# Feed-forward weights used unsplit as fp32 moving operands, 64-token products in two column tiles

**Profiler page.** How to read it: one execution, slowest core, us unless ns; L and a number is a source line. 1 busy time by engine, 2 the same in 40 slices (tenths; PEclk the granted TensorE clock), 3 DMA queues, 4 the chain that set the end, 5 groups by cost and what they waited for, 6 DMA issues and landing times.

```text
span 791.1 us, 9920 instructions; the slowest of 8 cores (781.3 to 791.1 us)
## 1 busy us (share of the span) xinstructions
PE 684.5 (87%) x3421; PEld 513.2 (65%) x3421; DVE 543.4 (69%) x1021; ACT 408.0 (52%) x673; POOL 29.7 (4%) x22
## 2 busy tenths in 40 slices
PE   0488776788998999999999998999979898987985
PEld 0367665666776777777888886787545455565664
DVE  2687566585755655445676458663997779899996
ACT  3773343623334234443214858353866676697771
POOL 0000002410000000000000221000000000000000
PEclk9998887897999999999999999999989999999898
DMA  8995534101011011011014536527783779999950
GB/s 244 337 327 179 149 143 159 54 0 54 1 54 53 2 53 54 1 54 54 7 48 156 218 136 226 202 97 269 246 307 111 292 256 341 343 349 321 325 205 13
DMA packets 22993, 127.40 MB, mean 161 GB/s; under 512 B 2944, under 2 KB 3200, under 8 KB 11424
## 3 DMA queue, kind: packets, MB, share of 16 engines
q1 hardware_dynamic: 19120, 115.56, 42.3%
q10 hardware_dynamic: 3536, 10.94, 4.4%
q0 software_dynamic: 288, 0.28, 0.1%
HBM read 123.36 MB, written 2.36 MB: 159 GB/s over the span
## 4 chain that ended last, share of the span: by engine, by line
PE 50%; DVE 28%; issue 8%; ACT 8%; DMA 4%; ACTq 1%; SPq 0%; DVEq 0%
PE pj L1160 30%; DVE w_lo L888 7%; DVE a_lo L888 6%; PE po L1409 5%; DMA arena<-in_ada_t 3%; PE pt L1364 2%; PE sc L1248 2%; DVE arena L1822 2%; ACT w_hi L1455 1%; PE sc L1227 1%; PE pt L1313 1%; DVE arena L1995 1%; PE sc L1247 1%; PE sc L1257 1%; PE sc L1333 1%
## 5 line engine op out<-in xcount | busy, mean ns | idle before, releaser
L1160 PE MATMUL pj<-w_hi,a_hi 128*128 128x512 f32 (+2 forms) x492 | 207.6, 422 | 14.0 <-DVE w_lo L888 7.3
L1160 PE MATMUL pj<-w_hi,a_lo 128*128 128x512 f32 (+2 forms) x492 | 196.7, 400 | 0.0
L1160 PE MATMUL pj<-w_lo,a_hi 128*128 128x512 f32 (+2 forms) x492 | 196.1, 399 | 0.0
L888 DVE TENSOR_TENSOR w_lo<-raw,w_hi 128x1024 fp32r<-128x1024 f32 x88 | 104.6, 1226 | 35.1 <-ACT w_hi L1455 34.1
L1160 PEld LDWEIGHTS pj<-w_hi,a_hi 128*128 128x128 f32 (+1 forms) x492 | 93.3, 190 | 35.8 <-DVE w_lo L888 9.7
L1455 ACT ACTIVATE w_hi<-raw 128x1024 fp32r<-128x1024 f32 x88 | 89.9, 1052 | 37.7 <-DMA raw<-in_weights 16.0
L1160 PEld LDWEIGHTS pj<-w_hi,a_lo 128*128 128x128 f32 (+1 forms) x492 | 92.8, 189 | 25.0 <-issue 1.2
L1160 PEld LDWEIGHTS pj<-w_lo,a_hi 128*128 128x128 f32 (+1 forms) x492 | 93.6, 190 | 18.3 <-issue 0.8
L1509 ACT ACTIVATE arena<-sc,nmax 128x512 f32<-128x512 f32 (+5 forms) x76 | 40.6, 537 | 104.3 <-DVE nmax L2012 53.6
L2012 DVE TENSOR_REDUCE nmax<-sc 128x1 f32<-128x512 f32 (+5 forms) x76 | 36.1, 504 | 48.7 <-PE sc L1257 44.5
L888 DVE TENSOR_TENSOR a_lo<-arena,a_hi 128x1024 fp32r<-128x1024 f32 x56 | 65.9, 1220 | 0.6 <-ACT a_hi L1455 0.2
(11 more groups left out here) (281 smaller groups left out, 988.9 us busy)
## 6 DMA issues: line engine op xcount, KB each, us to landing
raw<-in_weights SPq DMA_DIRECT2D x52, 1024.0 KB, 5.8
arena<-in_weights SPq DMA_DIRECT2D x45, 1024.0 KB, 8.9
arena<-in_ada_t SPq DMA_DIRECT2D x12, 1024.0 KB, 21.4
arena<-in_x ACTq DMA_DIRECT2D x4, 512.0 KB, 13.3
arena<-in_x ACTq DMA_DIRECT2D x1, 2048.0 KB, 11.3
x_rows<-arena ACTq DMA_DIRECT2D x4, 512.0 KB, 3.9
arena<-in_mem ACTq DMA_DIRECT2D x1, 1024.0 KB, 10.0
arena<-in_b_gate ACTq DMA_DIRECT2D x6, 136.0 KB
```

The source lines that it names most:

```text
L888: return V.tensor_tensor(lo[:, z].rearrange("p k n -> p (k n)"), raw_ring[pl.raw_slot[u]][:, half], hi[:, z].rearrange("p k n -> p (k n)") ...
L1160: mm = pe.matmul(dst, st[x], mv[y], start=b["first"] and i == 0 and z == 0, stop=b["last"] and i == last and z == 2)
```

**Old kernel.**

| | before |
|---|---|
| time, median of 3 | 792.49 us (791.94 to 794.87) |
| span of the profiled execution, slowest core | 791.1 us |
| PE (matmul) busy | 684.5 us, 87% |
| PEld (weight load) busy | 513.2 us, 65% |
| DVE (VectorE) busy | 543.4 us, 69% |
| ACT (ScalarE) busy | 408.0 us, 52% |
| granted TensorE clock, mean of this core | 0.943 |
| read from HBM | 123.36 MB |

**Computes.**

```python
h2 = rmsnorm_2(x, g_ffn)
a, b = jnp.split(h2 @ w_up, 2, axis=-1)      # w_up: 1024 x 5632
a = causal_dwconv3(a, ffn_conv_w, ffn_conv_b)
x = x + (jax.nn.silu(a) * b) @ w_down        # w_down: 2816 x 1024
```

**Change tried.** The units of beats UA, UB and DN ("direct") are no longer split. Their raw fp32 tiles are the moving operand, with an fp32 stationary operand, one product for each tile of weights. The UX units of the narrow group are still split. In UB and DN, even tiles of weights write the bank's rows 0 to 63 and odd tiles its rows 64 to 127, so that the two lie in different column tiles of TensorE; the same later step adds the halves. UA writes rows 0 to 67. A raw slot is free for the next transfer once TensorE has ended the unit's last beat, and no longer once the unit is split. A split is never made more than four units ahead.

```diff
+SPLIT_AHEAD = 4
...
+    pl.direct = {b["u"] for b in pl.beats if b["name"] in ("UA", "UB", "DN")}
...
     for u in range(o, nu):
+        if u in pl.direct:
+            pl.w_slot.append(None)
+            continue
...
     for u in range(2, nu):
+        if u in pl.direct:
+            continue
...
+        own_x2 = part(81, 0, 8 * OWN_W, "p (k t) -> p k t", t=OWN_W)
+        own_act = part(68, 0, 8 * OWN, "p (s b t) -> p s b t", s=2, b=4)
...
                     p = pl.raw_prev[u]
-                    if p is not None:
+                    if p in pl.direct:
+                        wait_beat(sp, pl.unit_end[p])
+                    elif p is not None:
                         for half in range(2):
                             wait_lo(sp, p, half)
...
+                    if direct:
+                        wv = raw_ring[pl.raw_slot[b["u"]]].rearrange("p h (k n) -> p h k n", k=2)
+                        for i, (a, q) in enumerate(b["kts"]):
+                            if i == (last + 1) // 2:
+                                for k in b["mid"]:
+                                    step(k)
+
+                            y = wv[:, q // 2, q % 2, 0:n]
+                            if b["name"] == "UA":
+                                mm = pe.matmul(bank[0:R, 0:n], own_x2[:, a - OWN_H, 0:R], y, start=b["first"] and i == 0,
+                                               stop=b["last"] and i == last)
+                                continue
+                            st = own_x2[:, a - OWN_H, 0:OWN] if b["name"] == "UB" else own_act[:, b["g"] % 2, a]
+                            mm = pe.matmul(bank[OWN * (i % 2):OWN * (i % 2) + OWN, 0:n], st, y,
+                                           start=b["first"] and i < 2, stop=b["last"] and i >= last - 1)
+                        mm.then_inc(beat_done, 1)
+                        return
...
-                        if packed:
-
-                            st = pack_h[:, a - OWN_H] if b["name"] == "UB" else pack_act[:, b["g"] % 2, a]
-                            for z, y in enumerate((wh, wl)):
-                                mm = pe.matmul(dst, st, y[:, q, 0:n], start=b["first"] and i == 0 and z == 0,
-                                               stop=b["last"] and i == last and z == 1)
-                            continue
...
                     elif kind == "fb":
                         nb = FFN_GROUPS[s["g"]]
                         dve.wait_ge(probs_ready, count["probs"][k])
-                        link(V.tensor_tensor(abuf[:, 0:nb, 0:OWN], fsi[:, 0:nb], p4[:, 0:nb, 0:OWN], ALU.mult))
                         wait_own_slot(dve, s)
-                        z = pack_act[:, s["g"] % 2, 0:nb]
-                        link(V.tensor_copy(z[:, :, 0:OWN], abuf[:, 0:nb, 0:OWN]))
-                        f(V.tensor_tensor(z[:, :, OWN:2 * OWN], abuf[:, 0:nb, 0:OWN], z[:, :, 0:OWN].bitcast(F32),
-                                          ALU.subtract))
+                        f(V.tensor_tensor(own_act[:, s["g"] % 2, 0:nb], fsi[:, 0:nb], p4[:, 0:nb, 0:OWN], ALU.mult))
```

More of the change, by code:

```diff
@@ L556, in finish_plan @@
     nu, o = len(pl.units), pl.first_own_unit
+    pl.direct = {b["u"] for b in pl.beats if b["name"] in ("UA", "UB", "DN")}
+    pl.nth_split = [sum(p not in pl.direct for p in range(u)) for u in range(nu)]
     ring, pl.raw_slot = [2, 3, o % 2, 1 - o % 2], [u % 2 for u in range(o)]
@@ L574, in finish_plan @@
         ring = ring[1:] + ring[:1]
-    before = lambda slots: [max((p for p in range(u) if slots[p] == slots[u]), default=None) for u in range(nu)]
+    before = lambda slots: [max((p for p in range(u) if slots[p] == slots[u]), default=None)
+                            if slots[u] is not None else None for u in range(nu)]
     pl.raw_prev, pl.w_prev = before(pl.raw_slot), before(pl.w_slot)
@@ L582, in finish_plan @@
     for u in range(2, nu):
-        at = pl.w_prev[u] + 1 if h < u < h + 6 and u != h + 1 else u - 1 if u <= o else o - 1 if u == o + 1 else o if u <= o + 4 else pl.w_prev[u] + 1
+        if u in pl.direct:
+            continue
+        at = pl.w_prev[u] + 1 if h < u < h + 6 and u != h + 1 else u - 1 if u <= o else o - 1 if u == o + 1 else o if u <= o + 4 else max(pl.w_prev[u] + 1, u - SPLIT_AHEAD)
         pl.split_at.setdefault(first_beat[at] if u != h + 1 else first_beat[h - 1] + 2, []).append(u)
@@ L756, in build @@
         raw_ring += [halves(view(28, 48))[:, :, 20 * 256:], halves(view(16, 8)), halves(view(56, 8))]
-        pack_h = a_hi[:, 4:6].rearrange("p k n -> p (k n)").rearrange("p (k n) -> p k n", n=2 * OWN)
-        pack_act = a_hi[:, 6:8].rearrange("p k (b n) -> p k b n", n=2 * OWN)
+        own_x2 = part(81, 0, 8 * OWN_W, "p (k t) -> p k t", t=OWN_W)
+        own_act = part(68, 0, 8 * OWN, "p (s b t) -> p s b t", s=2, b=4)
         fold = part(76, 0, OWN)
@@ L827, in build @@
         raw_in = [sem(f"raw_in{i}") for i in range(9)]
-        pack_ready = sem("pack_ready")
-        pack_lo_ready = sem("pack_lo_ready")
+        x2_turned = sem("x2_turned")
         fold_ready = sem("fold_ready")
@@ L879, in wait_lo, with wait_raw @@
         def wait_lo(eng, u, half):
-            eng.wait_ge(lo_dve_ready, 2 * u + half + 1)
+            eng.wait_ge(lo_dve_ready, 2 * pl.nth_split[u] + half + 1)
+        def wait_raw(eng, u):
+            r = pl.raw_slot[u]
+            eng.wait_ge(raw_in[r], 16 * (pl.raw_slot[:u].count(r) + 1))
         def low(V, eng, u, half):
-            eng.wait_ge(hi_ready, 2 * u + half + 1)
+            eng.wait_ge(hi_ready, 2 * pl.nth_split[u] + half + 1)
             z = slice(2 * half, 2 * half + 2)
@@ L1121, in projection @@
                         return hidden_layer(b)
+                    direct = b["u"] in pl.direct
                     if b["unit_first"]:
-                        wait_lo(pe, b["u"], 0)
+                        if direct:
+                            wait_raw(pe, b["u"])
+                        else:
+                            wait_lo(pe, b["u"], 0)
                     if b["first"] and b["name"] != "DN" and b["bank_prev"] is not None:
@@ L1131, in projection @@
                     wait_activations(pe, b)
-                    wh, wl = hi_ring[pl.w_slot[b["u"]]], lo_ring[pl.w_slot[b["u"]]]
                     n = b["n"]
                     bank = sc[b["bank"]] if b["name"] == "DN" else pj[b["bank"]]
[L1135 to L1139, removed]
-                    last = len(b["kts"]) - 1
+                    if b["name"] == "UA" and b["g"] == 0:
+                        pe.wait_ge(x2_turned, 1 if b["first"] else 2)
+                    last = len(b["kts"]) - 1
+                    if direct:
+                        wv = raw_ring[pl.raw_slot[b["u"]]].rearrange("p h (k n) -> p h k n", k=2)
[13 more added lines that the diff above has]
+                        return
+                    wh, wl = hi_ring[pl.w_slot[b["u"]]], lo_ring[pl.w_slot[b["u"]]]
+                    dst = bank[rows_of(b), 0:n]
                     for i, (a, q) in enumerate(b["kts"]):
@@ L1144, in projection @@
                                 step(k)
-                        if (b["unit_first"] or packed) and q == 2:
+                        if b["unit_first"] and q == 2:
                             wait_lo(pe, b["u"], 1)
-                        if packed:
-                            st = pack_h[:, a - OWN_H] if b["name"] == "UB" else pack_act[:, b["g"] % 2, a]
-                            for z, y in enumerate((wh, wl)):
-                                mm = pe.matmul(dst, st, y[:, q, 0:n], start=b["first"] and i == 0 and z == 0,
-                                               stop=b["last"] and i == last and z == 1)
-                            continue
                         if b.get("own"):
@@ L1446, in high @@
                     if half == 0:
-                        r = pl.raw_slot[u]
-                        act.wait_ge(raw_in[r], 16 * (pl.raw_slot[:u].count(r) + 1))
+                        wait_raw(act, u)
                         if pl.w_prev[u] is not None:
@@ L1583, in take @@
                         wait_own_slot(act, s)
+                        if s["src"] == "x2":
+                            k8 = s["kt"] - OWN_H
+                            A(own_x2[:, k8:k8 + 4, 0:R], own_turned(s), ACT.Copy).then_inc(x2_turned, 1)
                         done(A(own_hi[:, s["kt"]:s["kt"] + 4, 0:R], own_turned(s), ACT.Copy,
                                scale=0.5 if s["src"] == "merged" else 1.0), high_taken, "h")
-                        if s["src"] == "x2":
-                            A(pack_h[:, s["kt"]:s["kt"] + 4, 0:OWN], own_hi[:, s["kt"]:s["kt"] + 4, 0:OWN].bitcast(F32),
-                              ACT.Copy).then_inc(pack_ready, 1)
                         return
@@ L2181, in take @@
                                                  own_hi[:, kt, 0:R].bitcast(F32), ALU.mult, ALU.subtract))
-                        if s["src"] == "x2":
```

(2 more changed lines are left out.)

**Outcome.** The kernel now needs 1.0% less time.

The changed kernel takes 784.42 us (median of 4, 781.13 to 786.54) against 792.22 us for the kernel before: a ratio of 0.9897, 95% interval 0.9859 to 0.9935. It is about 8 us faster.

What follows compares the result with a forecast made beforehand. The prediction took the feed-forward stage to become bound by weight transfers: their end near 763 + 2 + 6 = 771 us, with some stalls 775, timed about 776 us, range 766 to 800.

Steps and rivals of the forecast that it cites:

- One unit lands every 3.1 us: Feed-forward stage before the change: a 1 MB weight unit lands every 3.1 us; VectorE's two subtractions take 2.36 us of that.
- The stage becomes bound by the transfers: Feed-forward stage after the change: transfers remain and end near 763 us; last unit used about 2 us after landing.
- The term of 6 us: End of the kernel: what follows the last product, 791 - 784.7 = 6 us, stays.
- Some stalls, 4 us of them: End of the feed-forward stage: some stalls move the span's end from 771 to 775 us.
- A UA unit goes from 2.8 to 3.6 us: TensorE, feed-forward: unsplit UA takes about 4 x 0.9 = 3.6 us; UB or DN about 1.9 side by side, 3.6 in turns.
- Side by side, a group needs 16 us: TensorE, six feed-forward units: 7.2 + 7.6 + 1 for transposes = 16 us, under the 18.3 us of their transfers.
- The other side: Feed-forward column tiles take turns: a group needs 22.6 us, kernel ends near 812 us; chance of slower overall 0.21.

**Why the prediction was right, and where its steps went.**

The direction was right, and the time is inside the range of 766 to 800 us. The kernel gained 8 us where 16 were forecast. What the change takes away was foreseen rightly; what bounds the stage afterwards was not, and the range was wide enough to hold the error.

**The main cause of the measured outcome.** Before, VectorE paced the feed-forward stage: it was busy 98.4 of the stage's 103.9 us on one core, and of the 14 us that TensorE idled there 8.2 were waits for low parts of weights and 4.3 for the VectorE step that forms and packs the 64 tokens. The change takes the splits, the packing and nearly all of these waits away. TensorE now runs almost without a stop, busy 90.8 of 96.7 us, and its own work is most of the stage. The stage fell from 105.2 to 96.0 us. With the splits done again on ScalarE and VectorE, but multiplied by nobody, it was 99.4 us, and with TensorE waiting for them as well 101.9 us (raw slots still held as in the changed kernel); the kernel then took 789.6 us, a ratio to before of 0.9969 with 1.0 inside the interval (0.9935 to 1.0003). So about 6 of the 9.2 us are shown to be the splits and the wait for them. The other 3.3 us match VectorE's remaining packing work (98.4 against 94.6 us busy), which was not put back alone.

**One unit lands every 3.1 us, VectorE spends 2.36 us of that on its low part, and the splits fill the chain of waits.** Right in the main: on the slowest core the subtractions are 46% of the chain of waits from 680 us on. The number of units taken out is 31 of 33 and not 30, since the one w_down unit of the narrow group is unsplit too: the changed kernel makes 132 half-unit subtractions where the kernel before made 194.

**The stage becomes bound by the transfers, which end near 763 us; the last unit is used about 2 us after it lands, and 6 us follow: 771 us.** This step failed. On the slowest core the transfers ended near 768 us, the last product ended 9.6 us later, at 777.6, and 5.5 us followed: 783.1. Behind the transfers stood TensorE's own backlog. The forecast compared rates, 16 us of TensorE against 18.3 us of transfers for each group. But the transfers begin ahead of the stage, so the sums count, and TensorE's whole work from the start of its stage is 90.8 us. It had been 90.0 us before: no time of TensorE's was saved. 90.8 us and the single wait of 5.1 us make 95.9 of the 96.7 us measured on that core. The term of 6 us was read from a row that holds only four of the last eight products; the last one ended at 786.2 us, and 4.9 us followed it before.

**Some stalls, 4 us of them.** The stalls were undersized, and one cause makes both. An unsplit raw slot is held until TensorE has used the unit, so right at the start the transfers stand: on the slowest core they moved only 204 GB/s from 680 to 690 us, and one transfer waited 13.8 us for a product, where before none waited longer than 7.6 us for a split. The UX units land later for it, ScalarE's copy of them stands ahead of an evacuation that TensorE needs, and TensorE idles 3.9 to 5.5 us, once on each core. With one raw slot fewer TensorE's work stayed the same and the stage grew by 2.9 us. With the UX units split two units ahead instead of four the stage fell by 3 us, to 93.0; 2.6 of the 5.1 us of idle time came back as a wait for the split itself. After the idle time, 5.1 us on one core, TensorE also ran at half its clock for 6 us, where it had run at full clock for 65 us before.

**A UA unit goes from 2.8 to 3.6 us; a UB or DN unit stays near 1.8 if the column tiles run side by side.** Right in both sizes: 3.53 and 1.77 us. The 3.6 was four times 0.9 us, while the one row of an unsplit product had 1.00 us; measured is 0.88. Two products in different tiles were seen to start 0.01 us apart, and the eight instructions of a UB unit took 1.77 us against 3.53 us for the eight of a UA unit. The Trainium skill, page "TensorEngine Tiling (Array Packing)", section "Key Properties", says that different tiles can execute in parallel; the trace agrees. The length of one unsplit product is 3.53 / 4 = 0.88 us for 512 columns, 3.8 times the 0.23 us between split products. The Trainium skill, page "FP8 and Floating Point Precision", section "TensorE Precision Notes", gives true fp32 four passes; the trace agrees in kind.

**Side by side, a group needs 16 us.** It needed 740.94 - 725.52 = 15.4 us from the first product of one group to that of the next on the slowest core. The size was right; what it implied was not, since the UA units take back what could have been gained. With UA split again and only UB and DN unsplit, TensorE's busy time fell by 4.9 us and the stage to 93.4 us; the kernel took 777.5 us.

**The other side: the tiles take turns, and the kernel ends near 812 us.** Did not happen: a UB unit took 1.77 us and not 3.6.

**What to carry to other kernels.**

When work is taken off the pacing engine, add up the whole remaining work of each other engine from the point where it can begin; a comparison of rates for each unit hides a backlog that is already there. A buffer that used to be freed by an early copy and is now freed only by its last use lets the transfer queue run less far ahead; count its slots again. Place early work by when its data lands: in ScalarE's program here, a copy that stood too far ahead of its transfer held up an evacuation that TensorE waited for. Here unsplit fp32 paid where two column tiles halve it (1.77 us a unit, where the split products take 1.8) and not for the 68-row product (3.53 us a unit against 2.8).

**What was not expected of the hardware.**

Products in two column tiles run side by side even when they are issued as tile 0, tile 0, tile 1, tile 1: the eight instructions took 1.76 us in that order and 1.77 us when alternating. Only when transposes stood between the halves did they lose it (1.82 us for half a unit).

The wait for the evacuation was followed by a loss of clock. On core 0 of the changed kernel TensorE ran for 65 us at full clock, idled 5.1 us until 751.29, and then ran at half clock (the 1.2 GHz level) for 6 us, its split products 0.43 instead of 0.23 us apart:

```profile
680.00:745.00 65.00, 65.00 (x245) 23.01 (x245) 14.92 (x62) 12.24 (x21) 0.00 (x0) 1.00 0.93 315
751.30:754.30 3.00, 3.00 (x9) 1.08 (x10) 2.93 (x11) 0.31 (x1) 0.00 (x0) 0.50 1.01 366
754.31:757.30 2.99, 2.99 (x9) 1.61 (x8) 1.01 (x5) 0.78 (x2) 0.00 (x0) 0.50 0.98 337
```

The clock also fell where TensorE had not waited. With the splits put back as unused work it was 0.86 from 690 to 710 us on core 0, and TensorE was busy for all of these 20 us; in the changed kernel, busy for all of them too, it was 1.00, and so it was with the other order of tiles, on the same chip as the unused splits:

```profile
690.00:710.00 20.00, 20.00 (x72) 7.61 (x71) 19.79 (x32) 17.61 (x20) 0.00 (x0) 0.86 0.99 318
```

Over the stage on core 0 the granted clock was 1.00 with the order of tiles that lost some overlap (98.2 us busy), 0.96 with the changed kernel (90.8 us), 0.93 with the unused splits on ScalarE and VectorE (95.4 us for the same 350 instructions), 0.96 with TensorE waiting for those splits as well (92.0 us), and 0.92 in the kernel before. Each is a single execution, and why the clock fell under the unused splits was not tested.
